# Feed-forward products of 512 columns, head sums in two rounded halves, three moved waits and three TensorE modulation sums in a one-core block of four layers

## The chip, the cores and the metric

The kernel is one program on one core of a Trainium2 chip. The metric is the device time of one execution in microseconds (us). Engines are named as in the profile: PE is TensorE, PEld its weight loads, DVE is VectorE, ACT is ScalarE, POOL is GpSimd, SP is the engine that issues most of the DMAs.

## What is computed

T = 256 tokens of D = 1024 features pass an HGRN2 layer, a forgetting-attention (FoX) layer, a sparse attention beside a pooling mixer ("ev"), a stick-breaking attention ("od"), and a feed-forward step behind each of the last two. What the change touches, cut from the reference:

```python
def _ada(c, w, b):
    return jax.nn.silu(c) @ w + b
...
        shift, scale, gate = jnp.split(_ada(c, mod_w[l], mod_b[l]), 3, axis=-1)
        h = _rms(x, norm_g[l]) * (1.0 + scale[:, None]) + shift[:, None]
...
    k = _rms(k, k_norm_g).transpose(0, 2, 1, 3)
...
    q = _rms(q.reshape(bsz, s, B_HEADS, HEAD_DIM), q_norm_g).transpose(0, 2, 1, 3)
...
def swiglu(h, w1, w3, w2):
    return (jax.nn.silu(h @ w1) * (h @ w3)) @ w2
```

All inputs are float32. `c` is one vector of 1024, the feed-forward width is 2816, there are 16 heads of 128 in the first two layers.

## The kernel before, in words

**Weights as a stream.** `weight_pieces` (L51) lists every weight matrix as pieces of 1 MB in the order of use. SP loads piece n into slot n % 3 of `raw` (three slots), waiting first for the release of piece n - 3 (`raw_use`). A piece gives two halves of 128 x 1024 numbers. ACT's `advance` (L1336) rounds each half to `w_hi`, DVE's `advance` (L1703) writes the rest `raw - w_hi` to `w_lo`; both rings have four places, so a half is split once PE has used the half four before it. Products are then three passes in a rounded format: high weights by high activations (`act_hi`), high weights by low activations (`act_lo`), low weights by high activations.

**PE's own order.** `features` (L680) makes 24 products of 256 columns for a half: eight times two that load the same high weights (L684, L685), then eight with the low weights (L688). `out_half` (L735 on) makes 12 products of 512 columns (L749, L750, L754). Results go to PSUM "units", four banks in turn; `open_unit` waits until ACT or DVE has read the unit four before. Before it reads a unit, an engine calls `unit_of`, which first calls `advance` up to three halves beyond that unit, and only then waits for the unit:

```python
            def unit_of(stage, i):
                u = FIRST[stage] + i
                advance(unit_half[u] + NSPLIT - 1)
                dve.wait_ge(unit_ready, u + 1)
                return unit_bank(u)
```

**Start.** The modulations are 16 blocks m of 512 columns, each in two halves q of four row blocks. The first eight halves (m = 0 to 3) are the first eight pieces. For each, DVE's `mod_sum` (L1785) multiplies four 128 x 512 tiles by a column of silu(c) and adds them to `acc` (L1795, L1797); PE's `mod_columns` (L819) adds `acc` over the partitions with four one-column float32 products (L829), `mod_take` writes the shift or scale. `x` is loaded behind piece 3; ACT makes its root mean square, DVE a diagonal of it, PE's `norm` (L802, products at L813) turns x, ACT and DVE write `act_hi` and `act_lo`. The first projection follows.

**Norms of heads.** For each of eight "k" and eight "q" units, ACT squares the bank (L1505), PE sums the squares over partitions with one float32 product by a matrix of ones (`head_square_sums`, L952, product at L959), ACT makes the inverse root (L1512, L1513), DVE multiplies. `head_square_sums(n)` stands behind the projection of unit n + 1. POOL splits layer norm outputs (L566, L568) and head outputs (L542, L545).

**ev.** ACT reads the values' unit with `unit_of("ev_v", 0)` (L1589 copies it); PE turns them (L1106), multiplies the pooled features by `pool_w`, which is a piece of the stream (L1116), then makes the logits (L1131). DVE meanwhile chooses 64 keys per query.

**od.** DVE copies the last keys with `take_keys(3)` behind head 10 (L2207, copy at L2177); PE's first product of the output projection uses that bank's group and waits for the copy.

**Feed-forward** (L1186, L1646, L2153). For each pair i of 11 pairs of 128-column blocks: two `w1` halves and two `w3` halves by `features`, gate and up of one block in the two halves of one bank, then (for pair i - 2) two `w2` halves by `out_half`. ACT makes silu of the gate part (L1651), DVE multiplies (L2158) and splits.

Of the kernel before, what the change touches and what calls it, by code (L numbers as in the profile page):

```python
# [8 lines left out]
ACT = mybir.ActivationFunctionType  # L9
F32 = mybir.dt.float32  # L10
# [40 lines left out]
def weight_pieces():  # L51
# [10 lines left out]
    for n in range(16):  # L62
        pieces.append(("kv", n))
        if 1 <= n <= 4:
# [3 lines left out]
    pieces += [("ev_qi", 0), ("ev_small", 0), ("ev_u", 0), ("ev_u", 1), ("ev_q", 0), ("ev_q", 1), ("ev_kv", 0),  # L68
               ("pool_w", 0)]
# [18 lines left out]
def units():  # L88
# [25 lines left out]
    add("up0", "v" * FC)  # L114
# [8 lines left out]
    add("up1", "v" * FC)  # L123
# [3 lines left out]
def build(nc, a, const, mask, out):  # L127
# [7 lines left out]
    with ExitStack() as ctx:  # L135
# [13 lines left out]
        act_hi = sb("act_hi", [P, 16, T], F32R)  # L149
        act_lo = sb("act_lo", [P, 16, T], F32R)  # L150
# [87 lines left out]
        fb_in = sem("forget_bias_in")  # L238
        c_turned, rows_turned, cols_ready = sem("c_turned"), sem("rows_turned"), sem("cols_ready")
        silu_c_ready = sem("silu_c_ready")  # L240
        unit_ready = sem("unit_ready")
# [31 lines left out]
        for n, piece in enumerate(PIECES):  # L273
            kind = piece[0]
            first_half[n] = len(HALVES)
            if kind in ("mod", "pool_w"):
                continue
# [55 lines left out]

        half_use = {}
        unit_half = {}
        raw_use = {}
        for n, piece in enumerate(PIECES):
            if piece[0] == "mod":
                raw_use[n] = (mod_summed, 2 * piece[1] + piece[2] + 1)
            elif piece[0] != "pool_w":  # L340
                raw_use[n] = (lo_done, first_half[n + 1])
# [18 lines left out]
        for name in ("sig_ready ln_ready scan_ready exp_ready spread_ready spread_exp kin_ready "  # L360
                     "out_hi ot_split fx_split ds_split sb_split kst_turned kst_copied att_ready att_masked even_states state_ready state_saved o_ready "
                     "osq_ready osq_hi osq_lo ossq_ready ossq_read orstd_ready o_used ot_ready "
                     "hsq_ready hssq_ready hrstd_ready "
# [5 lines left out]
                     "up_silu g_full g_hi sb_far sb_z sb_ln sb_soft sb_lo sb_log sb_exp sb_o sb_out"  # L369
# [14 lines left out]
        def piece_dma(n):  # L384
# [21 lines left out]
            if kind == "pool_w":  # L406
                return by_k(s[:, 0:4 * P], 4), a["ev_pool_w_2"][0].rearrange("g c d -> c g d")
# [36 lines left out]
        h_r = work[:, 1024:2048].rearrange("p (b n) -> p b n", b=2)  # L444
        f_a, f_b = work[0:HA, 2048:2048 + T], work[0:HA, 2304:2304 + T]
# [17 lines left out]
        pooled = big[:, 1, 2656:2656 + 4 * T].rearrange("p (g t) -> p g t", g=4)  # L463
        score = big[:, 3, 0:S3]
# [19 lines left out]
        g_full = work[:, 512:1024].rearrange("p (b t) -> p b t", b=2)  # L484

# [37 lines left out]
        def _(pool):  # L523
# [3 lines left out]
            pool.wait_ge(mod_summed, 8)  # L527
# [35 lines left out]
            for u in range(4):  # L563
# [6 lines left out]
            for h in range(HA):  # L570
                if h == KD:
                    pool.wait_ge(unit_ready, FIRST["q"] + 8)
                split_output(h, o_full[:, h % 2, :], st("fx_out"), st("fx_split"), fox_chunk(h))
# [1684 lines left out]
```

## Time and profile before

| | |
|---|---|
| median of 3 runs | 1276.47 us (1275.19 to 1277.43) |
| the profiled execution's own time | 1274.47 us |
| its span | 1272.7 us |
| PE busy | 1203.4 us, 95% of the span |
| DVE, ACT, POOL busy | 791.8, 622.7, 135.0 us |
| moved by DMA | 219.93 MB, 173 GB/s on average |
| mean granted TensorE clock | 0.992 of 2.4 GHz |

A row of an engine's timeline gives the start, the duration, the engine, the line and the operands. On PE the ends are modelled and successive products overlap, so the pace is read from start to start. A float32 product stands as two rows; the rounded format as one.

### The profile page before, as it was taken

Reading aid. Unit: us, or ns where it says so; the run is one execution under the profiler, and the core shown is the slowest. Engines: PE = TensorE matmul, PEld = TensorE weight load, DVE = VectorE, ACT = ScalarE, POOL = GpSimd, SP = SyncE. Lnnn points to the kernel's source line nnn. Section 1 sums busy time; section 2 is a strip of 40 time slices with the busy share of each in tenths; the row PEclk is TensorE's granted clock in tenths of the full one; section 3 lists DMA queues with packets and bytes.
Section 4 is the critical chain, followed back from the end, with each engine's and each line's share of the span. In section 5 each row is a group of like instructions: output and inputs, shape, how many; then the busy total and the mean of one; then the engine's idle time right before and its main releaser. Section 6 shows DMA issues by size and latency. Waiting matters only on the chain.

```text
span 1272.7 us, 21012 instructions
## 1 busy us (share of the span) xinstructions
PE 1203.4 (95%) x8565; PEld 1109.3 (87%) x8565; DVE 791.8 (62%) x1253; ACT 622.7 (49%) x980; POOL 135.0 (11%) x175
## 2 busy tenths in 40 slices
PE   2999998999989999999999889999999988999998
PEld 2999998988788999887789679999989976999997
DVE  6887998766586453555558755555554645655554
ACT  2457623455456454555355664444454655444442
POOL 0200000055030000021105010000000433000000
PEclk9899999999999999999999999999999989999999
DMA  9996779802557466332442435555645324555552
GB/s 323 297 318 197 231 249 308 273 1 87 183 169 242 138 203 192 100 100 100 141 132 76 165 117 185 195 176 189 198 135 164 115 86 133 166 193 174 196 176 90
DMA packets 164960, 219.93 MB, mean 173 GB/s; under 512 B 5884, under 2 KB 135840, under 8 KB 164864
## 3 DMA queue, kind: packets, MB, share of 16 engines
q1 hardware_dynamic: 163840, 216.69, 52.6%
q0 software_dynamic: 1024, 1.90, 0.5%
q8 instruction: 68, 1.11, 0.4%
q14 instruction: 28, 0.23, 0.1%
HBM read 217.53 MB, written 1.05 MB: 172 GB/s over the span
## 4 chain that ended last, share of the span: by engine, by line
PE 72%; DVE 13%; DMA 7%; ACT 5%; issue 2%; SPq 0%; ACTq 0%; DVEq 0%
PE ps L684 11%; PE ps L688 11%; PE ps L685 11%; PE ps L749 6%; PE ps L750 5%; PE ps L754 5%; DMA raw_weights<-in_a_w_in 5%; DVE w_lo L1715 4%; PE ps L727 3%; PE ps L723 3%; PE ps L722 3%; DVE acc L1797 2%; ACT w_hi L1346 2%; PE ps L893 1%; PE ps L992 1%
## 5 line engine op out<-in xcount | busy, mean ns | idle before, releaser
L1715 DVE TENSOR_TENSOR w_lo<-raw_weights,w_hi 128x1024 fp32r<-128x1024 f32 x348 | 428.1, 1241 | 270.7 <-ACT w_hi L1346 269.2
L1346 ACT ACTIVATE w_hi<-raw_weights 128x1024 fp32r<-128x1024 f32 x348 | 362.7, 1056 | 373.8 <-PE ps L688 96.9
L684 PE MATMUL ps<-act_hi,w_hi 128*128 128x256 f32 x1632 | 407.5, 287 | 4.2 <-ACT w_hi L1346 4.0
L685 PE MATMUL ps<-act_lo,w_hi 128*128 128x256 f32 x1632 | 399.9, 283 | 0.0
L684 PEld LDWEIGHTS ps<-act_hi,w_hi 128*128 128x128 f32 x1632 | 312.3, 191 | 11.8 <-issue 8.8
L685 PEld LDWEIGHTS ps<-act_lo,w_hi 128*128 128x128 f32 x1632 | 312.6, 192 | 3.3 <-issue 2.6
L688 PE MATMUL ps<-act_hi,w_lo 128*128 128x256 f32 x1632 | 229.3, 283 | 0.7 <-DVE w_lo L1715 0.6
L688 PEld LDWEIGHTS ps<-act_hi,w_lo 128*128 128x128 f32 x1632 | 210.4, 192 | 1.4 <-DVE w_lo L1715 1.4
L749 PE MATMUL ps<-w_hi,act_hi 128*128 128x512 f32 x328 | 130.9, 399 | 4.7 <-issue 3.3
L750 PE MATMUL ps<-w_hi,act_lo 128*128 128x512 f32 x328 | 129.1, 394 | 0.0
L754 PE MATMUL ps<-w_lo,act_hi 128*128 128x512 f32 x328 | 89.7, 392 | 0.1
L1797 DVE SCALAR_TENSOR_TENSOR acc<-raw_weights,small,acc 128x512 f32<-128x512 f32 x112 | 84.2, 752 | 5.1 <-DMA raw_weights<-in_mod_w 1.6
L722 PE MATMUL ps<-w_hi,act_hi 128*128 128x256 f32 x320 | 80.5, 288 | 1.8 <-ACT w_hi L1346 1.8
L723 PE MATMUL ps<-w_hi,act_lo 128*128 128x256 f32 x320 | 79.7, 286 | 0.0
L749 PEld LDWEIGHTS ps<-w_hi,act_hi 128*128 128x128 f32 x328 | 62.2, 190 | 19.7 <-issue 4.5
L754 PEld LDWEIGHTS ps<-w_lo,act_hi 128*128 128x128 f32 x328 | 62.1, 189 | 13.7 <-DVE w_lo L1715 0.6
L750 PEld LDWEIGHTS ps<-w_hi,act_lo 128*128 128x128 f32 x328 | 62.3, 190 | 12.0
L722 PEld LDWEIGHTS ps<-w_hi,act_hi 128*128 128x128 f32 x320 | 62.2, 194 | 2.5 <-issue 2.0
L723 PEld LDWEIGHTS ps<-w_hi,act_lo 128*128 128x128 f32 x320 | 62.2, 195 | 0.5 <-issue 0.5
L542 POOL CAST act_hi<-work 128x256 fp32r<-128x256 f32 x44 | 24.7, 562 | 286.0 <-DVE work L2012 218.9
L604 POOL TENSOR_TENSOR work_rounded<-work,work_rounded 128x384 fp32r<-128x384 f32 x16 | 22.7, 1419 | 280.7 <-DVE work_rounded L2204 280.7
L1651 ACT ACTIVATE work<-ps 128x256 f32<-128x256 f32 x44 | 16.9, 385 | 68.3 <-PE ps L688 68.2
(262 smaller groups left out, 1392.0 us busy)
## 6 DMA issues: line engine op xcount, KB each, us to landing
raw_weights<-in_ffn_w SPq DMA_DIRECT2D x66, 1024.0 KB, 5.1
raw_weights<-in_a_w_in SPq DMA_DIRECT2D x32, 1024.0 KB, 6.2
raw_weights<-in_mod_w SPq DMA_DIRECT2D x24, 1024.0 KB, 5.8
raw_weights<-in_kv_w SPq DMA_DIRECT2D x16, 1024.0 KB, 5.8
raw_weights<-in_b_w_in SPq DMA_DIRECT2D x16, 1024.0 KB, 5.5
raw_weights<-in_od_w_qkv SPq DMA_DIRECT2D x12, 1024.0 KB, 5.2
raw_weights<-in_kv_mod_w SPq DMA_DIRECT2D x8, 1024.0 KB, 5.5
raw_weights<-in_a_w_out SPq DMA_DIRECT2D x8, 1024.0 KB, 4.9
```

The costliest lines, as they stand in the source:

```text
L684: pe.matmul(dst, wh[:, k, :], act_hi[:, base + k, :], start=(k == 0), stop=False)
L685: pe.matmul(dst, wh[:, k, :], act_lo[:, base + k, :], start=False, stop=False)
L688: ins = pe.matmul(dst, wl[:, k, :], act_hi[:, base + k, :], start=False, stop=(k == KD - 1))
L722: pe.matmul(dst, act_hi[:, base + k, tok], wh[:, k, :], start=(k == 0), stop=False)
L723: pe.matmul(dst, act_lo[:, base + k, tok], wh[:, k, :], start=False, stop=False)
L727: ins = pe.matmul(dst, act_hi[:, base + k, tok], wl[:, k, :], start=False, stop=(k == KD - 1))
L749: pe.matmul(dst, act_hi[:, chunk, tok], wh[:, cols_], start=first, stop=False)
L750: pe.matmul(dst, act_lo[:, chunk, tok], wh[:, cols_], start=False, stop=False)
L754: ins = pe.matmul(dst, act_hi[:, chunk, tok], wl[:, cols_], start=False, stop=last)
L1346: act.activation(half_view(w_hi, s), HALVES[s][2], ACT.Copy).then_inc(hi_done, 1)
L1715: dve.tensor_tensor(half_view(w_lo, s), HALVES[s][2], half_view(w_hi, s).bitcast(F32), ALU.subtract).then_inc(lo_done, 1)
L1797: ins = dve.scalar_tensor_tensor(out=acc[:, m % 2, :], in0=w[:, k, :], scalar=c, in1=acc[:, m % 2, :], op0=ALU.mult, op1=ALU.add)
```

## The change

- The feed-forward's `w1` and `w3` halves (all but the first `w1` pair of a layer) use a new `wide_features`: `act_hi` and `act_lo` are now one tensor, and one product of 512 columns takes the high weights once by both. A half fills a whole bank, high sums in columns 0 to 255, the low sums in 256 to 511. ACT copies the low part out, DVE adds the high part to it. There are four units for a pair in place of two.
- The sums of squares of the sixteen k and q units are made from two rounded halves: ACT squares the bank twice, POOL writes the difference, PE makes two products in the rounded format.
- Three waits are moved: `pool_w` leaves the stream and is loaded by a DMA of POOL's; the copy of the "ev" values and the copy of the last "od" keys wait for their unit without `advance` ahead of it.
- Halves (0, 1), (1, 1) and (3, 1) of the modulations are summed by PE from the raw weights, 16 one-column float32 products each; the slot of such a piece is released by `mod_cols`, when PE is through with the whole block. `norm(0)` is moved ahead of `mod_columns(2)`, the DMA of `x` ahead of that of piece 3, and DVE's order at the start is written out. ACT's first norm waits for `eps_written`.

```diff
-    pieces += [("ev_qi", 0), ("ev_small", 0), ("ev_u", 0), ("ev_u", 1), ("ev_q", 0), ("ev_q", 1), ("ev_kv", 0),
-               ("pool_w", 0)]
+    pieces += [("ev_qi", 0), ("ev_small", 0), ("ev_u", 0), ("ev_u", 1), ("ev_q", 0), ("ev_q", 1), ("ev_kv", 0)]
...
-    add("up0", "v" * FC)
+    add("up0", "aavv" + "v" * (2 * FC - 4))
...
+        BY_TENSOR = ((0, 1), (1, 1), (3, 1))
...
-            if piece[0] == "mod":
-                raw_use[n] = (mod_summed, 2 * piece[1] + piece[2] + 1)
+            if piece[0] == "mod" and piece[1:] in BY_TENSOR:
+                raw_use[n] = (mod_cols, piece[1] + 1)
+            elif piece[0] == "mod":
+                raw_use[n] = (mod_summed, sums_up_to(*piece[1:]))
...
+            def low_squares(n):
+
+                pool.wait_ge(st("hsq_hi"), n + 1)
+                if n >= 1:
+                    pool.wait_ge(st("hssq_ready"), n if n < 8 else n - 1)
+                pool.tensor_tensor(sq_lo(n), h_sq[:, n % 2, :], sq_hi(n).bitcast(F32), ALU.subtract)\
+                    .then_inc(st("hsq_lo"), 1)
+
+            for n in range(8):
+                low_squares(n)
+                if 1 <= n <= 4:
+                    split_self(n - 1)
...
+            def wide_features(bank, s, base):
+
+                wh, wl = by_k(half_flat(w_hi, s)), by_k(half_flat(w_lo, s))
+                both = bank.rearrange("p (j t) -> p j t", j=2)
+                for k in range(KD):
+                    pe.matmul(both, wh[:, k, :], act_both[:, :, base + k, :], start=(k == 0), stop=False,
+                              skip_group_check=True)
+                wait_lo(s)
+                for k in range(KD):
+                    ins = pe.matmul(bank[:, 0:T], wl[:, k, :], act_hi[:, base + k, :], start=False, stop=(k == KD - 1),
+                                    skip_group_check=True)
...
+                if (m, 1) in BY_TENSOR:
+                    n = AT[("mod", m, 1)]
+                    wait_loaded(pe, n)
...
+                    for c in range(4):
+                        for k in range(4):
+                            pe.matmul(bank[:, c:c + 1], w[:, k, c * P:(c + 1) * P], silu_c[:, 4 + k:5 + k],
+                                      start=(c == 0 and k == 0), stop=False, skip_group_check=True)
+                    pe.wait_ge(mod_summed, sums_up_to(m, 1))
...
-            mod_columns(2)
             norm(0)
+            mod_columns(2)
             mod_columns(3)
...
+                if count < 16:
+                    pe.matmul(square_bank(count), mat, sq_hi(count), start=True, stop=False)
+                    pe.matmul(square_bank(count), mat, sq_lo(count), start=False, stop=True)\
+                        .then_inc(st("hssq_ready"), 1)
+                    return
...
+                    for kind in ("w1", "w1", "w3", "w3")[0 if i else 2:]:
+                        bank = open_unit(f"up{layer}")
+                        s = next_half(kind)
+                        close_unit(wide_features(bank, s, SELF), s)
+                        used(s)
...
-            bank = unit_of("ev_v", 0)
+            act.wait_ge(unit_ready, FIRST["ev_v"] + 1)
+            bank = unit_bank(FIRST["ev_v"])
...
+                    low_half(gate_sum[:, c % 2, :], gate_unit(c), "gate_low")
+                    wait_read(act, f"up{layer}", gate_unit(c))
+                    wait_read(act, f"up{layer}", up_unit(c - 2))
+                    act.activation(silu_a[:, c % 2, :], gate_sum[:, c % 2, :], ACT.Silu).then_inc(st("up_silu"), 1)
+                    if c % 2 == 1:
+                        up_low(c - 1)
+                        up_low(c)
...
+                        dve.tensor_tensor(gate_sum[:, d % 2, :], bank[:, 0:T], gate_sum[:, d % 2, :], ALU.add)\
...
+                    dve.tensor_tensor(up_sum[:, c % 2, :], bank[:, 0:T], up_sum[:, c % 2, :], ALU.add)\
...
-                            take_keys(3)
+                            dve.wait_ge(unit_ready, FIRST["od_k3"] + 1)
+                            dve.tensor_copy(odk[:, 6:8, :], unit_bank(FIRST["od_k3"]).rearrange(
+                                "p (h t) -> p h t", h=2)).then_inc(unit_free["v"], 1)
```

PE at the start of the program, before (`mod_columns` 0, 1 and 2 at L829, then `norm(0)` at L813; names in brackets are semaphores it waits for):

```order
L838 MATMUL ps<-cst_matrices,work 128x120 [waits rows_a_in]
L829 MATMUL ps<-cst_matrices,acc 128x1 [waits mod_piece_summed]
L829 MATMUL ps<-cst_matrices,acc 128x1 x3
L829 MATMUL ps<-cst_matrices,acc 128x1 [waits mod_piece_summed]
L829 MATMUL ps<-cst_matrices,acc 128x1 x3
L829 MATMUL ps<-cst_matrices,acc 128x1 [waits mod_piece_summed,mod_cols_read]
```

The same place now:

```order
L909 MATMUL ps<-cst_matrices,work 128x120 [waits rows_a_in]
L887 MATMUL ps<-small,raw_weights 128x1 [waits silu_c_ready,raw1_loaded]
L887 MATMUL ps<-small,raw_weights 128x1 x15
L891 MATMUL ps<-cst_matrices,acc 128x1 [waits mod_piece_summed]
L891 MATMUL ps<-cst_matrices,acc 128x1 x3
L887 MATMUL ps<-small,raw_weights 128x1 [waits silu_c_ready,raw0_loaded]
L887 MATMUL ps<-small,raw_weights 128x1 x15
L891 MATMUL ps<-cst_matrices,acc 128x1 [waits mod_piece_summed]
L891 MATMUL ps<-cst_matrices,acc 128x1 x3
L869 MATMUL ps<-big,x 128x128 [waits rstd_diagonal_done]
```

Sixteen raw products stand ahead of the four old ones in `mod_columns(0)` and (1), and `norm(0)` has moved ahead of the third. SP, the same stretch now (behind the first three pieces and the rows of vectors: `x`, then pieces 3 to 7, the `a_in` pieces 8 and 9 and piece 10):

```order
L1395 DMA x<-in_x 128x2x1024
L1392 DMA raw_weights<-in_mod_w 128x4x512 [waits mod_piece_summed]
L1392 DMA raw_weights<-in_mod_w 128x4x512 [waits mod_cols_ready]
L1392 DMA raw_weights<-in_mod_w 128x4x512 [waits mod_piece_summed]
L1392 DMA raw_weights<-in_mod_w 128x4x512 [waits mod_cols_ready]
L1392 DMA raw_weights<-in_mod_w 128x4x512 [waits mod_piece_summed]
L1392 DMA raw_weights<-in_a_w_in 128x8x256 [waits mod_piece_summed] x2
L1392 DMA raw_weights<-in_mod_w 128x4x512 [waits mod_cols_ready]
```

Pieces 4, 6 and 10 now wait for PE's column sums. DVE around the last keys' copy in "od", before:

```order
L2202 SCALAR_TENSOR_TENSOR work<-ps,work 128x384 [waits sb_log,sb_ln]
L2204 SCALAR_TENSOR_TENSOR work_rounded<-ps,work 128x384
L1715 TENSOR_TENSOR w_lo<-raw_weights,w_hi 128x1024 [waits half_hi_written] x2
L2177 COPY big<-ps 128x512 [waits unit_ready]
L2202 SCALAR_TENSOR_TENSOR work<-ps,work 128x384 [waits sb_log,sb_ln]
```

and now:

```order
L2321 SCALAR_TENSOR_TENSOR work<-ps,work 128x384 [waits sb_log,sb_ln]
L2323 SCALAR_TENSOR_TENSOR work_rounded<-ps,work 128x384
L2327 COPY big<-ps 128x512 [waits unit_ready]
L2321 SCALAR_TENSOR_TENSOR work<-ps,work 128x384 [waits sb_log,sb_ln]
L2323 SCALAR_TENSOR_TENSOR work_rounded<-ps,work 128x384
```

The two splits are no longer ahead of the copy.

## Rows read from the trace of the kernel before

**Rows 1.** The page: busy time, share of the span, instructions.
```profile
PE 1203.4 (95%) x8565; PEld 1109.3 (87%) x8565; DVE 791.8 (62%) x1253; ACT 622.7 (49%) x980; POOL 135.0 (11%) x175
```
**Rows 2.** PE's timeline in the first feed-forward: starts of halves.
```profile
850.63 0.28 PE L684 MATMUL ps<-act_hi,w_hi 128*128 128x256 f32 x1
...
853.51 0.40 PE L749 MATMUL ps<-w_hi,act_hi 128*128 128x512 f32 x1
...
856.26 0.39 PE L749 MATMUL ps<-w_hi,act_hi 128*128 128x512 f32 x1
...
858.98 0.28 PE L684 MATMUL ps<-act_hi,w_hi 128*128 128x256 f32 x1
```
**Rows 3.** One pair's stretch: length, busy by engine, clock, DMA share, GB/s.
```profile
845.00:862.00 17.00, 17.00 (x123) 16.04 (x122) 9.47 (x12) 6.91 (x8) 0.00 (x0) 1.00 0.57 186
```
**Rows 4.** Groups of 760 to 940 us: busy, mean ns, idle before.
```profile
L2158 DVE TENSOR_TENSOR work<-ps,work 128x256 f32<-128x256 f32 x22 | 9.4, 426 | 15.5 <-ACT work L1651 15.5
...
L1651 ACT ACTIVATE work<-ps 128x256 f32<-128x256 f32 x22 | 8.5, 385 | 34.1 <-PE ps L688 34.1
```
**Rows 5.** PE's timeline around one sum of squares in k.
```profile
365.92 1.02 PE L959 MATMUL ps<-work,cst_matrices 128*128 128x512 f32 x2
...
366.90 0.28 PE L685 MATMUL ps<-act_lo,w_hi 128*128 128x256 f32 x1
```
**Rows 6.** ACT and PE around the second sum of k.
```profile
374.12 0.58 ACT L1505 ACTIVATE work<-ps 128x512 f32<-128x512 f32 x1
...
374.75 1.12 PE L959 MATMUL ps<-work,cst_matrices 128*128 128x512 f32 x2 [2.03 <-ACT work L1505]
```
**Rows 7.** POOL's subtraction of 512 columns: ns min/median/max, where.
```profile
L568 POOL TENSOR_TENSOR act_lo<-big,act_hi x4: 1298/1565/2172, 354.2 to 362.5; 128x512 fp32r<-128x512 f32 x4
```
**Rows 8.** DVE's weight splits while POOL works, and after.
```profile
359.75 3.74 DVE L1715 TENSOR_TENSOR w_lo<-raw_weights,w_hi 128x1024 fp32r<-128x1024 f32 x2 [0.74 <-ACT w_hi L1346]
...
367.34 2.36 DVE L1715 TENSOR_TENSOR w_lo<-raw_weights,w_hi 128x1024 fp32r<-128x1024 f32 x2
```
**Rows 9.** ACT and PE around the first sum of q.
```profile
512.29 0.60 ACT L1505 ACTIVATE work<-ps 128x512 f32<-128x512 f32 x1 [1.76 <-PE ps L688]
...
514.97 1.02 PE L959 MATMUL ps<-work,cst_matrices 128*128 128x512 f32 x2
```
**Rows 10.** PE, DVE and PE in "ev".
```profile
705.49 0.44 PE L1106 MATMUL ps<-cst_matrices,big 128*128 128x128 f32 x2 [3.38 <-ACT big L1589]
...
707.04 0.74 DVE L1956 SCALAR_TENSOR_TENSOR big<-ps,cols,work 128x512 f32<-128x512 f32 x1
...
707.84 0.93 PE L1131 MATMUL ps<-big 64*128 64x128 f32 x8 [0.18 <-DVE big L1956]
```
**Rows 11.** DVE and PE in "od", and the clock of a stretch there.
```profile
1035.76 0.68 DVE L2177 COPY big<-ps 128x512 f32<-128x512 f32 x1
...
1036.54 0.77 PE L749 MATMUL ps<-w_hi,act_hi 128*128 128x512 f32 x1 [3.32 <-issue]
...
1041.80 0.35 PE L1256 MATMUL ps<-work_rounded,cst_matrices 128*128 128x256 f32 x1
...
1038.00:1040.00 2.00, 2.00 (x6) 1.61 (x5) 0.13 (x1) 0.00 (x0) 1.52 (x3) 0.50 0.49 201
```
**Rows 12.** PE's timeline at the start.
```profile
13.82 1.72 PE L829 MATMUL ps<-cst_matrices,acc 128*128 128x1 f32 x8
...
29.70 6.34 PE L813 MATMUL ps<-big,x 128*128 128x128 f32 x32
35.88 0.95 PE L829 MATMUL ps<-cst_matrices,acc 128*128 128x1 f32 x8
```
**Rows 13.** DVE at the start: one half's sum, then the wait for the next.
```profile
24.74 3.11 DVE L1797 SCALAR_TENSOR_TENSOR acc<-raw_weights,small,acc 128x512 f32<-128x512 f32 x4 [1.09 <-DMA raw_weights<-in_mod_w]
```
**Rows 14.** The page's DMA issues, and SP's timeline at the start.
```profile
raw_weights<-in_mod_w SPq DMA_DIRECT2D x24, 1024.0 KB, 5.8
...
13.46 10.58 SPq L1317 DMA_DIRECT2D raw_weights<-in_mod_w  x4
```

More of the change, by code:

```diff
@@ L275, in build @@
             first_half[n] = len(HALVES)
-            if kind in ("mod", "pool_w"):
+            if kind == "mod":
                 continue
@@ L332, in wait_read, with sums_up_to @@
             eng.wait_ge(unit_free[UNITS[u][1]], before(UNITS[u][1], u))
+        BY_TENSOR = ((0, 1), (1, 1), (3, 1))
+        def sums_up_to(m, q):
+            return sum((i, j) not in BY_TENSOR for i in range(m + 1) for j in range(2) if (i, j) <= (m, q))
         half_use = {}
@@ L1115, in _ @@
                     pe.wait_ge(st("ev_mixed"), g + 1)
-                    ins = pe.matmul(bank[:, j * T:(j + 1) * T], wp[:, g, :], mixed[:, g, :], start=True, stop=True)
+                    ins = pe.matmul(bank[:, j * T:(j + 1) * T], pool_w[:, g, :], mixed[:, g, :], start=True, stop=True)
                 close_unit(ins, half[0] - 1)
-            raw_use[n] = (unit_ready, unit[0])
             pair_rows = [slice(HD2 * e, HD2 * e + HD2) for e in range(2)]
@@ L1504, in square_unit @@
                     act.wait_ge(st("hssq_ready"), n - 1)
-                act.activation(h_sq[:, n % 2, :], bank, ACT.Square).then_inc(st("hsq_ready"), 1)
+                if n >= 16:
+                    act.activation(h_sq[:, n % 2, :], bank, ACT.Square).then_inc(st("hsq_ready"), 1)
+                else:
+                    if n == 8:
+                        act.wait_ge(self_lo, 4)
+                    act.activation(h_sq[:, n % 2, :], bank, ACT.Square)
+                    act.activation(sq_hi(n), bank, ACT.Square).then_inc(st("hsq_hi"), 1)
                 count[0] += 1
@@ L1827, in _ @@
             dve.wait_ge(cols_ready, 1)
-            for m in range(1, 4):
-                if m == 3:
-                    rstd_diagonal(0, 0)
-                    rstd_diagonal(0, 1)
-                mod_sum(m, 0)
-                mod_sum(m, 1)
-                mod_take(m - 1)
+            mod_sum(1, 0)
+            mod_take(0)
+            rstd_diagonal(0, 0)
+            rstd_diagonal(0, 1)
+            mod_sum(2, 0)
+            mod_sum(2, 1)
+            mod_take(1)
+            mod_sum(3, 0)
+            mod_take(2)
             advance(0)
```

133 lines of the change are left out of this document (89 added, 44 removed).

## The prediction

> **What bounds the kernel now.** The page comes first: PE is busy for 95% of the span, DVE for 62%, ACT for half [rows 1]. Since the ends of products are modelled, the pace has to be read from starts in PE's timeline. In a feed-forward, half follows half without a gap [rows 2], and a stretch of 17 us there holds 9.5 us of DVE and 6.9 us of ACT [rows 3]. So PE's own pace is the bound almost everywhere, and the time changes by PE's work, or by the places where PE stands still. Of these I looked for the ones that the edits touch: the start, the sums of squares, "ev" and "od".
>
> **The wide products.** The 24 products of 256 columns of a half last from 850.63 to 853.51, 2.88 us, 0.120 us each. Twelve of 512 columns last from 856.26 to 858.98, 2.72 us, 0.2267 us each [rows 2]. Two narrow ones thus cost 0.240 us and one wide one 0.2267: each product carries about 13 ns beside its columns. A half has eight pairs, and 42 halves in each of two layers become wide: 84 x 8 = 672 pairs x 13.3 ns = **-9.0 us**. Added are, for a pair of blocks, four copies on ACT (0.385 us, the price of the silu) and four additions on DVE (0.426 us, the price of the multiplication) [rows 4]: ACT goes from 6.9 to 8.4 and DVE from 9.5 to 11.2 of 17 us [rows 3]. PE opens a bank four units later, which is a whole pair's gate or up products and two `w2` halves away, over 8 us, so I cost the hand-overs at nothing; if they were late, PE would wait in `open_unit`. The bounds: -17.9 us, if a wide product cost its 512 columns at 2.4 GHz and nothing else (0.2133 us), which no row shows, and nothing, if the two separate blocks of `act_both` stream no faster than two products. I stay with the row of the same width.
>
> The Trainium skill (TensorE: Matmul & The Clock Gate, section Back-to-back issue gap) gives a warm product a fixed cost of 2.5 ns beside its columns. By it the 672 pairs would save 1.7 us in place of 9.0; the trace's 0.120 and 0.2267 us speak against it, and the sum goes by them.
>
> **The sums of squares.** The float32 sum and the first product behind it take 366.90 - 365.92 = 0.98 us, less 0.12 for that product: 0.86 us [rows 5]. Two rounded products of 512 columns take 0.45 [rows 2]. The gain of 0.40 us is there sixteen times, -6.4 us; in the q part they now stand between float32 products, and I take 0.1 us off for each of seven changes of format: **-5.7 us**. The chain ahead of the sum is longer: ACT squares twice (0.48 us more from start to start) and POOL subtracts (1.3 to 2.2 us [rows 7]). Where does PE notice? It asks for a sum one whole unit (5.8 us) after the unit's end, except at two places. At the second sum of k, ACT is late (it waited for a DMA): it squares at 374.12 and PE, 2 us idle, starts at 374.75 [rows 6]. Then the second square ends near 375.2, POOL near 376.6: 1.9 us later. Against it works that POOL no longer splits layer norm outputs while DVE makes the first weight splits, which cost 3.74 us for two in place of 2.36 [rows 8]; with it works that these POOL instructions now fall where DVE sums modulations, and slow those. I take **+1.5 us**, between -2.4 (only the relief) and +7 (four splits and eight subtractions each hold DVE for 0.7 us at a place where it sets the next load). At the first sum of q the square starts at 512.29 and PE needs it at 514.97 [rows 9]; the new chain ends at 512.8 + 0.6 + 1.6 = 515.0, and the last sum of q stands behind two head splits on POOL: **+0.5 us** for both (0 to 1.5).
>
> The Trainium skill (SBUF — State Buffer, section SBUF: two separate sides) says that a POOL instruction and a DVE instruction with two SBUF inputs exclude each other for their whole length. By it each of the eight subtractions could hold DVE for its 1.6 us, 13 us of DVE; the trace agrees in kind (1.4 us more for two splits).
>
> **The three waits.** In "ev" PE stands 3.38 us before it turns the values at 705.49. But its next step, the logits at 707.84, waits for DVE's normed keys, started at 707.04 [rows 10], and DVE is busy without a gap with the choice of keys ahead of them. The wait is removed and the next ends at the same time: **0** (between -3.4 and 0). In "od" the copy of the keys stands behind two splits; it starts at 1035.76, and PE begins at 1036.54 after 3.32 us. It then runs at the lower clock (granted 0.50, the 1.2 GHz level): the twelve products last to 1041.80, 5.26 us in place of 2.72 [rows 11]. PE came free at 1036.54 - 3.32 = 1033.2 and had filled the bank before; without the splits the copy (0.68 us) ends at about that time. The splits that PE needs for its next product were made earlier, so nothing else is late there. The 3.4 us and the 2.5 us of the slow clock both go: **-5.9 us** (-3 if another wait of a few us takes its place). `pool_w` outside of the stream lets the "ev" output weights come earlier, where no wait of PE ended on them: 0.
>
> **The start.** Here the change costs. A one-column float32 product is two rows: eight rows take 1.72 us at 13.82, so 0.21 us a row; at 35.88, after PE had worked on for some time, 0.95 us for eight, 0.10 a row [rows 12]. The granted clock reads 1.00 there, but the pace is that of the lower level. Sixteen raw products are 32 rows, 6.7 us slow or 3.4 fast, and PE can start them at 13.8 only, behind the rows of vectors. Then the column sums of m = 0 end at 22.2 (slow; before, at 13.82 + 1.72 = 15.5), and piece 4, which SP sent at 13.46 [rows 14], leaves at 22.3 and lands 5.8 us later [rows 14], at 28.1. DVE saves three sums of 3.1 us [rows 13], but waits for the pieces. Following the slots: column sums of m = 1 at 30.6, `norm(0)` (6.2 us slow) to 36.9, sums of (2, 0) and (2, 1) to 34.3, piece 6 landed at 36.5 and piece 7 at 39.7 (186 GB/s at a DMA share of 0.57 [rows 3] make 3.2 us a piece when several are under way), its raw products to 46.4, the last four to 48.1. Before, that point was 35.88 + 0.95 = 36.8: +11.3 us if all is slow. All fast, with loads of 5.0 us: 36.0, and the first projection, half speed before, is fast as well, -3.3 us. If PE gets to the upper level 7 us after it starts, as it did in `norm(0)`, and loses it while it waits for piece 7, the same steps give 21.4 for m = 0, 25.7 for m = 1, piece 7 at 36.9 and the last column sums at 45.3, +8.5; as part of that may be fast again, I take **+8.0 us**. `x` arriving earlier serves nothing, since its diagonal waits for `mod_take(0)`.
>
> **The sum.** -9.0 - 5.7 + 1.5 + 0.5 - 5.9 + 0 + 8.0 = -10.6 us on 1274.47 us, the profiled execution's own time, so 1263.9; that execution lies 2.0 us under the median of the runs, and against the median of 1276.47 it is **1265.9 us**.
>
> **The rivals.** (a) The start costs little or gains, because the raw products find PE at the upper clock or the loads have slack that I don't see: for it, the three DVE sums saved; against it, the slow rows at 13.82. With -3.3 to +2 us there in place of +8.0 it gives 1254.6 to 1259.9, say 1257. (b) POOL and DVE hinder one another in k and PE starves at each unit: +7 in place of +1.5, 1271.4. (c) The wide product saves only 2.5 ns, the skill's rule named above; as a mechanism, the 13 ns is a cost of switching banks that stays: -1.7 in place of -9.0, 1273.2. (d) Slower: the moving operand of two blocks, 16 KB apart, breaks the overlap with the next weight load in `wide_features`. It decides from 10.6 / 672 = 0.0158 us more a product, that is from 0.2425 us. A weight load takes 1109.3 / 8565 = 0.130 us on average [rows 1]; if it were not hidden, a wide product would take 0.2133 + 0.130 = 0.343 us, 0.116 more, and the time 1265.9 + 78 = 1344. Against it: the twelve products of `out_half` change weights at each and read 0.2267 [rows 2]. (e) The waits are not repaired and new ones eat the gains in "od" too: 1274 to 1278.
>
> **How the numbers follow.** A measurement of this kernel can tell 0.2%, 2.6 us, from no change. My forecast has 0.58, (a) 0.20, (b) 0.08, (c) 0.05, (d) 0.04, (e) 0.05. Faster holds the first four, 0.91; (e) is within 0.2%, 0.05; (d) slower, 0.04. The start's own bounds (-3.3 to +11.3) reach from 1254.6 to 1269.2; with (b) and most of (c) the range is 1255 to 1273, leaving out (d), (e) and the far end of (a).
>
> **What would show it.** In the changed profile: starts of the wide products 0.227 us apart, a half in 2.80 us or less and a pair of blocks in 16.7; sums of squares 0.45 us; PE's stand ahead of the turned values gone and one of about 3.5 us ahead of the first logits in its place; the first "od" output product right behind the weighted values, clock 1.00; at the start 32 rows of raw products from 13.8 to 20.5 and piece 4 sent after 20 us; the first projection starting 5 to 10 us later than before. It is wrong if the first projection starts before 40 us, if a wide product takes 0.24 us or more, or if PE waits for POOL at more than two sums.

## The result, and the profile after

The changed kernel takes **1272.6 us** (median of seven runs), the kernel before 1277.4 (seven runs). The ratio is 0.9962, 95% interval 0.9945 to 0.9979: about 4.8 us faster, where 10.6 were forecast. The time lies at the upper edge of the range, 1255 to 1273. One of the seven executions, the profiled one, was a slower one at a lower granted clock (1315.65 us, 0.949), so every row below is of the second profile of the same kernel (run e1_same, own time 1272.63 us, span 1270.8), and the ratios and the medians of the experiments leave such executions out.

The page's busy row and its row of the granted clock:

```profile
PE 1211.7 (95%) x7989; PEld 1096.9 (86%) x7989; DVE 818.0 (64%) x1325; ACT 658.1 (52%) x1080; POOL 161.6 (13%) x192
...
PEclk9899999999999999999999999999999999999999
```

PE has 576 instructions fewer than before and is still busy for 8 us longer [rows 1], while the span shrank by 1.9 us. Busy time on PE is modelled and overlapping, so it does not decide; starts do. This table is made from starts of products in five traces: for each stage the us from the mark that ends the stage before it to its own mark. "Projection" is the first product of the projection behind a norm; the last mark alone is an end, that of the last product.

```
stage (its end mark)                        before  changed  no start  no wide  no squares
start, to the first projection               39.45    46.94     39.08    49.81       47.60
first and second part, to norm(1)           307.29   307.86    304.45   306.88      307.25
norm(1), to its projection                    6.78     6.78      6.77     6.79        6.78
k, to its eighth sum of squares              62.68    65.62     63.18    64.63       63.13
v and on, to q's first sum                   98.77    98.38     98.38    98.38       98.76
q, to its eighth sum                         78.19    75.42     75.42    75.42       78.19
heads, to norm(2)                            55.26    55.54     55.51    55.49       55.28
ev up to its last sum of squares             52.68    52.67     52.65    52.67       52.68
ev, values and logits, to norm(3)            44.38    45.92     45.83    46.44       44.36
norm(3), to its projection                    5.48     6.62      5.48     6.66        6.72
first feed-forward, to norm(4)              187.53   183.72    183.73   187.53      183.73
norm(4)                                       4.65     4.65      4.65     4.65        4.64
od, to norm(5)                              132.17   126.38    126.37   126.38      126.39
norm(5)                                       6.58     7.35      6.77     5.48        6.76
second feed-forward, to the last end        186.98   183.18    183.16   186.98      183.18
sum                                        1268.87  1267.03   1251.43  1274.19     1265.45
```

Read the first two columns. The two feed-forwards give 3.81 and 3.80 us, "od" 5.79, q 2.77. The start takes 7.49, k 2.94, "ev" 1.54, the third and the fifth norm 1.14 and 0.77. The first and second part take 0.57 and the heads 0.28. The sum is -1.84 us. Medians differ by 4.8, since the profiled execution of before was a short one (1274.47 against 1277.43); the stages show where time went, the medians how much.

**The start.** PE's timeline (start, us, engine, line, operation, operands, count, idle time before with its releaser), then SP's:

```profile
13.57 6.84 PE L887 MATMUL ps<-small,raw_weights 128*128 128x1 f32 x32
20.27 1.84 PE L891 MATMUL ps<-cst_matrices,acc 128*128 128x1 f32 x8
21.98 6.97 PE L887 MATMUL ps<-small,raw_weights 128*128 128x1 f32 x32
28.81 1.84 PE L891 MATMUL ps<-cst_matrices,acc 128*128 128x1 f32 x8
30.52 5.77 PE L869 MATMUL ps<-big,x 128*128 128x128 f32 x32
...
38.41 4.20 PE L887 MATMUL ps<-small,raw_weights 128*128 128x1 f32 x32 [1.34 <-issue]
42.48 1.84 PE L891 MATMUL ps<-cst_matrices,acc 128*128 128x1 f32 x8
46.94 0.58 PE L710 MATMUL ps<-act_both,w_hi 128*128 128x256 f32 x1 [2.62 <-DVE work L1854]
```
```profile
22.15 0.92 SPq L1392 DMA_DIRECT2D raw_weights<-in_mod_w  x2
30.68 0.92 SPq L1392 DMA_DIRECT2D raw_weights<-in_mod_w  x2
```

Each raw half is 32 rows; the first two groups cost 6.7 and 6.8 us, 0.21 us a row, and only the third is faster, 4.07 us. Pieces 4 and 5 leave from 22.15 on, where piece 4 had left at 13.46 [rows 14]; pieces 6 and 7 leave from 30.68 on. Before, eight rows a block was all that PE had to do here [rows 12]. The length of this stage is not fixed: with the same instructions in it, it takes 46.94, 49.81 and 47.60 us in three of the traces (changed, no wide, no squares in the table).

**The feed-forward.** Starts of wide halves in PE's timeline, and a stretch of 17 us (columns as in [rows 3]):

```profile
853.58 2.00 PE L739 MATMUL ps<-act_both,w_hi 128*128 128x512 f32 x8
855.42 1.12 PE L743 MATMUL ps<-act_both,w_lo 128*128 128x256 f32 x8
856.37 2.00 PE L739 MATMUL ps<-act_both,w_hi 128*128 128x512 f32 x8
858.21 1.12 PE L743 MATMUL ps<-act_both,w_lo 128*128 128x256 f32 x8
859.16 2.00 PE L739 MATMUL ps<-act_both,w_hi 128*128 128x512 f32 x8
```
```profile
841.00:858.00 17.00, 17.00 (x92) 14.65 (x91) 10.95 (x17) 8.57 (x13) 0.00 (x0) 1.00 0.57 188
```

A half takes 856.37 - 853.58 = 2.79 us in place of 2.88 [rows 2], eight wide products of it 1.84, 0.230 each. ACT works 8.57 us and DVE 10.95 of 17, and PE has no idle time.

**k.** ACT, DVE, POOL and PE around the fourth sum of squares:

```profile
395.57 1.06 ACT L1420 ACTIVATE w_hi<-raw_weights 128x1024 fp32r<-128x1024 f32 x1 [5.41 <-DMA raw_weights<-in_kv_w]
396.54 0.58 ACT L1585 ACTIVATE work<-ps 128x512 f32<-128x512 f32 x1
397.01 0.59 ACT L1586 ACTIVATE big_rounded<-ps 128x512 fp32r<-128x512 f32 x1
397.46 1.22 DVE L1821 TENSOR_TENSOR w_lo<-raw_weights,w_hi 128x1024 fp32r<-128x1024 f32 x1
...
397.68 2.13 POOL L601 TENSOR_TENSOR big_rounded<-work,big_rounded 128x512 fp32r<-128x512 f32 x1 [4.97 <-ACT big_rounded L1586]
...
399.86 0.79 PE L1034 MATMUL ps<-big_rounded,cst_matrices 128*128 128x512 f32 x1 [2.96 <-POOL big_rounded L601]
```

The chain reads from top to bottom. ACT waits 5.41 us for a load before it can split a weight half, and only then squares. Before, PE would begin its float32 sum some 0.6 us after the square began [rows 6]; now a second square and 2.13 us of POOL stand between. PE waits 2.96 us. The waits of PE for POOL in k (total, times, longest) are these two and no more, the other one of 2.31 us at the second sum:

```profile
PE ps L1034 <- POOL big_rounded L601: 5.3, 2, 3.0
```

The stage is 2.94 us longer, and the waits are not all of it. From sum to sum, the way to the first sum is 0.69 us longer, that from the third to the fourth 2.74 and that from the fourth to the fifth 1.21; the other five are 0.15 to 0.39 shorter each. The first and the last of these losses go with the clock. These are stretches of the first products of k and of the products behind the fourth sum, and then the first products of k before (columns as in [rows 3]):

```profile
361.60:365.60 4.00, 4.00 (x21) 4.00 (x22) 3.86 (x8) 3.52 (x8) 0.00 (x0) 0.59 0.00 0
...
399.80:403.80 4.00, 3.94 (x18) 3.75 (x19) 3.91 (x3) 3.97 (x6) 3.92 (x4) 0.57 0.76 216
```
```profile
353.50:357.50 4.00, 3.98 (x33) 4.00 (x34) 3.86 (x8) 3.58 (x8) 3.83 (x4) 1.00 0.02 4
```

Behind the fourth sum the way to the next takes 7.82 us; in this trace it takes 6.32 where the clock stays at 1.00 (second to third sum), so the 1.2 GHz level costs 1.50 us there.

**ev.** PE's timeline, then the clock of two stretches:

```profile
713.01 1.13 PE L1193 MATMUL ps<-big 128*128 128x256 f32 x4 [1.70 <-DVE big L2066]
715.94 0.93 PE L1207 MATMUL ps<-big 64*128 64x128 f32 x8 [1.80 <-DVE big L2066]
717.20 0.68 PE L805 MATMUL ps<-w_hi,act_both 128*128 128x512 f32 x1 [0.34 <-DVE act_both L2213]
```
```profile
714.00:717.00 3.00, 1.07 (x9) 0.52 (x8) 2.97 (x6) 1.78 (x3) 0.00 (x0) 1.00 0.26 31
717.00:721.00 4.00, 3.80 (x10) 3.01 (x11) 3.90 (x15) 1.87 (x8) 0.00 (x0) 0.57 0.59 239
```

The 3.38 us stand ahead of the turned values [rows 10] has gone. The logits start at 715.94, 8.10 us later than before, and everything ahead of "ev" stood 8.11 later: the wait moved on, as forecast, though in two parts, 1.70 us ahead of the second pair of pooled products and 1.80 ahead of the logits. What was not forecast is the row behind it: the clock granted over the first output weights is 0.57, most of it at the 1.2 GHz level, and the twelve products take 4.51 us (717.20 to 721.71) in place of about 2.94 (709.12 to 712.06 before).

**od.** PE around the first output product, and the clock of a stretch there:

```profile
1039.82 0.39 PE L1347 MATMUL ps<-work,big 128*64 128x128 f32 x4
1040.23 0.47 PE L805 MATMUL ps<-w_hi,act_both 128*128 128x512 f32 x1
```
```profile
1036.00:1040.00 4.00, 4.00 (x38) 3.56 (x34) 1.58 (x3) 3.49 (x7) 0.88 (x1) 1.00 0.12 49
```

The first output product follows the weighted values without a stand, at the 2.4 GHz level, and the next group starts 2.84 us later, where it took 5.26 [rows 11].

### The profile page after: what moved, and what is told of

It is laid out like the page before. It is cut to its first block, busy times and chain, and to the rows that moved or that the text cites. A ratio compares the mean times of both kernels' runs of the same rounds, so it can differ in the third digit from the quotient of the medians.

```text
span 1313.8 us, 20254 instructions
## 1 busy us (share of the span) xinstructions
PE 1256.0 (96%) x7989; PEld 1134.3 (86%) x7989; DVE 823.1 (63%) x1325; ACT 658.1 (50%) x1080; POOL 156.1 (12%) x192
## 4 chain that ended last, share of the span: by engine, by line
PE 79%; DVE 10%; ACT 5%; DMA 5%; issue 1%; SPq 0%; POOL 0%; ACTq 0%; DVEq 0%
PE ps L739 12%; PE ps L743 6%; PE ps L727 6%; PE ps L731 6%; PE ps L728 6%; PE ps L805 5%; PE ps L806 5%; PE ps L810 5%; DVE w_lo L1821 3%; DMA raw_weights<-in_a_w_in 3%; PE ps L783 3%; PE ps L779 3%; PE ps L778 3%; PE ps L964 2%; DVE acc L1905 2%; ACT w_hi L1420 2%
## 5 line engine op out<-in xcount | busy, mean ns | idle before, releaser
L1821 DVE TENSOR_TENSOR w_lo<-raw_weights,w_hi 128x1024 fp32r<-128x1024 f32 x348 | 432.9, 1255 | 246.9 <-ACT w_hi L1420 245.2
L727 PE MATMUL ps<-act_both,w_hi 128*128 128x256 f32 x960 | 242.2, 290 | 2.8 <-ACT w_hi L1420 2.5
L728 PE MATMUL ps<-act_both,w_hi 128*128 128x256 f32 x960 | 236.4, 284 | 0.0
L727 PEld LDWEIGHTS ps<-act_both,w_hi 128*128 128x128 f32 x960 | 184.6, 192 | 9.0 <-issue 6.5
L728 PEld LDWEIGHTS ps<-act_both,w_hi 128*128 128x128 f32 x960 | 184.8, 193 | 1.7 <-issue 1.4
L739 PE MATMUL ps<-act_both,w_hi 128*128 128x512 f32 x672 | 167.8, 392 | 0.0
L739 PEld LDWEIGHTS ps<-act_both,w_hi 128*128 128x128 f32 x672 | 121.9, 189 | 22.5
L731 PE MATMUL ps<-act_both,w_lo 128*128 128x256 f32 x960 | 135.4, 284 | 0.2 <-DVE w_lo L1821 0.2
L805 PE MATMUL ps<-w_hi,act_both 128*128 128x512 f32 x328 | 131.5, 401 | 1.3 <-POOL act_both L570 1.0
L806 PE MATMUL ps<-w_hi,act_both 128*128 128x512 f32 x328 | 130.0, 396 | 0.0
L731 PEld LDWEIGHTS ps<-act_both,w_lo 128*128 128x128 f32 x960 | 124.5, 193 | 0.6 <-DVE w_lo L1821 0.6
L743 PEld LDWEIGHTS ps<-act_both,w_lo 128*128 128x128 f32 x672 | 91.7, 190 | 6.5
L743 PE MATMUL ps<-act_both,w_lo 128*128 128x256 f32 x672 | 93.7, 282 | 0.0
L810 PE MATMUL ps<-w_lo,act_both 128*128 128x512 f32 x328 | 89.7, 393 | 0.1
L778 PE MATMUL ps<-w_hi,act_both 128*128 128x256 f32 x320 | 78.6, 283 | 3.3 <-ACT w_hi L1420 3.3
L779 PE MATMUL ps<-w_hi,act_both 128*128 128x256 f32 x320 | 78.5, 283 | 0.0
L805 PEld LDWEIGHTS ps<-w_hi,act_both 128*128 128x128 f32 x328 | 62.6, 191 | 16.5 <-POOL act_both L570 2.1
L810 PEld LDWEIGHTS ps<-w_lo,act_both 128*128 128x128 f32 x328 | 62.4, 191 | 13.9 <-DVE w_lo L1821 0.6
L806 PEld LDWEIGHTS ps<-w_hi,act_both 128*128 128x128 f32 x328 | 62.7, 191 | 12.1
```

What stands on the lines that cost most here:

```text
L727: pe.matmul(dst, wh[:, k, :], act_hi[:, base + k, :], start=(k == 0), stop=False)
L728: pe.matmul(dst, wh[:, k, :], act_lo[:, base + k, :], start=False, stop=False)
L731: ins = pe.matmul(dst, wl[:, k, :], act_hi[:, base + k, :], start=False, stop=(k == KD - 1))
L739: pe.matmul(both, wh[:, k, :], act_both[:, :, base + k, :], start=(k == 0), stop=False, skip_group_check=True)
L743: ins = pe.matmul(bank[:, 0:T], wl[:, k, :], act_hi[:, base + k, :], start=False, stop=(k == KD - 1), skip_group_check=True)
L778: pe.matmul(dst, act_hi[:, base + k, tok], wh[:, k, :], start=(k == 0), stop=False)
```

## The experiments

Four runs, on one chip, beside runs of the kernel before there (median 1276.81 us). Times are medians.

**e1_same: the changed kernel again.**

> The changed kernel once more, for a profile at the full clock and three more pairs of times. Both theories: 1272.6 us, 0.996 of before. In the first profile of it (at a lower clock in parts) the first full pair of rounded products (L727) starts at 57.19, where before it started at 47.83, so the start costs 9.4 us. Theory 1 (the sizes of the forecast hold elsewhere but for a few us): wide products 0.2267 us apart, pairs of blocks 16.7 us, sums of squares 0.45 us, no stand ahead of the last keys of od; then 14 us are gained behind the start. Theory 2 (one term behind the start fails altogether): one stretch, the feed-forwards, the sums of k and q, or ev and od, is as long as before.

Measured: 1272.65 us, ratio 0.9957 (0.9932 to 0.9983), its profile shown above. Both theories hold a part: the pace of wide products, the sums in q and the end of the stand in "od" came as sized, and one stretch behind the start, k, is longer than before (65.6 against 62.7 us). So is "ev". The start costs 7.5 us in this profile, not 9.4, and behind it 9.3 us are gained, not 14.

**e2_no_start: all sixteen half modulations on DVE, the old order.**

```diff
-        BY_TENSOR = ((0, 1), (1, 1), (3, 1))
+        BY_TENSOR = ()
...
+                if n == 3:
                     sp.dma_start(x[:, :, :], a["x"][0].rearrange("(t p) n -> p t n", p=P)).then_inc(x_in, 16)
...
-            norm(0)
             mod_columns(2)
+            norm(0)
             mod_columns(3)
...
-            mod_sum(1, 0)
-            mod_take(0)
...
+            for m in range(1, 4):
+                if m == 3:
+                    rstd_diagonal(0, 0)
+                    rstd_diagonal(0, 1)
+                mod_sum(m, 0)
+                mod_sum(m, 1)
+                mod_take(m - 1)
```

> The change without its start: all sixteen half modulations summed on DVE, x loaded after piece 4, norm(0) behind the third column sums, DVE's old order. Theory 1 (the 9.4 us of the start are a plain delay of everything behind it): the first full pair of products back at 47.8, time 1272.6 - 9.4 = 1263. Theory 2 (the later start is partly made up behind it, as the queue of loads is then further ahead): 1266 to 1270.

Measured: **1259.4 us**, ratio 0.9854 (0.9829 to 0.9878). Undoing the start gives 13.2 us back, more than either theory had, and neither says why. The profiled execution is 15.6 us of span under e1_same, 2.4 of which is that this execution was the shortest of its four runs. By the table, 7.86 us lie before the first projection; 3.41 in the first and second part; 2.44 in k; 1.14 and 0.58 in the third and fifth norm.

Do the stages behind the start pay for later loads? SP's first weight loads behind the start, in e1_same and then in e2_no_start:

```profile
44.35 0.37 SPq L1392 DMA_DIRECT2D raw_weights<-in_mod_w  x1
46.00 0.37 SPq L1392 DMA_DIRECT2D raw_weights<-in_a_w_in  x1
```
```profile
34.48 0.37 SPq L1392 DMA_DIRECT2D raw_weights<-in_mod_w  x1
38.14 0.37 SPq L1392 DMA_DIRECT2D raw_weights<-in_a_w_in  x1
```

The first of them is 9.87 us later, but the next one 7.86, just as much as PE's first projection. In the first part e1_same does fall back: counted from the first projection, its 480th product starts at 67.7 us, against 65.6 in e2_no_start and 65.7 before. It makes most of that up, and at norm(1) it is 0.57 us behind the kernel before and 3.41 behind e2_no_start. The other 2.84 lie between two kernels that both have the old start (307.29 and 304.45 us in this stage), so the new start is not their cause, and no run shows what is.

In k the loads are not later at all. Counted from the start of k, SP sends the loads of k's weights at -27.7, -22.2, -11.4, 12.4, 17.8 and 28.4 us in e1_same and at -27.7, -22.2, -11.4, 12.3, 17.8 and 28.5 in e2_no_start; the square of the fourth sum starts at 34.96 and 34.87. What differs comes behind it. The same place in e2_no_start:

```profile
386.32 1.27 POOL L601 TENSOR_TENSOR big_rounded<-work,big_rounded 128x512 fp32r<-128x512 f32 x1 [6.37 <-ACT big_rounded L1587]
386.49 2.18 DVE L1822 TENSOR_TENSOR w_lo<-raw_weights,w_hi 128x1024 fp32r<-128x1024 f32 x1
...
387.64 0.50 PE L1034 MATMUL ps<-big_rounded,cst_matrices 128*128 128x512 f32 x1 [0.89 <-POOL big_rounded L601]
```

In e1_same DVE's weight split began 0.22 us ahead of POOL's subtraction, the split took 1.22 us and POOL 2.13; here POOL began 0.17 us ahead, took 1.27, and the split took 2.18. That is 0.86 us of PE's wait. The rest is mostly the clock: here the 1.2 GHz level follows the stand at the second sum, and PE comes 1.1 us later to the fourth, waits that much less, and goes on at 1.00 behind it.

```profile
371.70:375.70 4.00, 3.99 (x19) 3.85 (x20) 3.69 (x4) 2.55 (x4) 1.81 (x2) 0.57 0.39 125
```

PE's waits for POOL fall from 5.3 to 2.8 us, and that is the 2.4 us of k. e3_no_wide has the new start and reaches its fourth sum 37.32 us behind the start of k, e2_no_start without it at 37.34. The two norms differ by the clock, as told below. So in these profiles 7.9 us are seen to be the start's own. As that stage took 46.9 to 49.8 us in three profiles and 39.08 without the edit, up to 10.7 of the 13.2 may be; the cause of the rest stays open.

**e3_no_wide: the feed-forwards as before.** The edit takes out the units table's `"aavv" + "v" * (2 * FC - 4)`, `wide_features`, the four copies and the four additions, and makes `act_hi` and `act_lo` two tensors again:

```diff
-                    for kind in ("w1", "w1", "w3", "w3")[0 if i else 2:]:
-                        bank = open_unit(f"up{layer}")
-                        s = next_half(kind)
-                        close_unit(wide_features(bank, s, SELF), s)
-                        used(s)
+                    for j in range(2 if i else 0):
+                        s = next_half("w1")
+                        used(s, features(banks[j][:, 0:T], s, SELF))
+                    for j in range(2):
+                        s = next_half("w3")
+                        features(banks[j][:, T:2 * T], s, SELF).then_inc(unit_ready, 1)
...
```

> The change with the feed-forward blocks as before (two narrow products for each gate and up block of weights, no copies, no additions). Theory 1 (13.3 ns a pair of products, hand-overs hidden): 9.0 us longer than the changed kernel, 1281.6. Theory 2 (2.5 ns a pair): 1.7 us longer, 1274.3. Theory 3 (the pace gains 9.0 us but new hand-overs take half of it back): 1277.

Measured: 1280.38 us, ratio 1.0027 (1.0016 to 1.0038), 7.7 us above e1_same. By stage it is 3.81 and 3.80 us, and 84 halves times 0.09 us are 7.6. Theory 1 holds with a size of 7.6 in place of 9.0; the 1.7 us of theory 2 and the hand-overs of theory 3 are out.

**e4_no_squares: sixteen float32 sums, POOL's old order.**

```diff
-            def split_self(u):
-
+            for u in range(4):
                 pair = slice(2 * u, 2 * u + 2)
...
-            for n in range(8):
-                low_squares(n)
-                if 1 <= n <= 4:
-                    split_self(n - 1)
...
-                    pe.matmul(square_bank(count), mat, sq_hi(count), start=True, stop=False)
-                    pe.matmul(square_bank(count), mat, sq_lo(count), start=False, stop=True)\
-                        .then_inc(st("hssq_ready"), 1)
...
+                act.activation(h_sq[:, n % 2, :], bank, ACT.Square).then_inc(st("hsq_ready"), 1)
```

> The change with the sixteen float32 sums of squares of k and q as before (and the splits of the second norm ahead of the head splits on POOL as before). Theory 1 (0.40 us a sum less 2.0 us of chain and changes of format): 3.7 us longer than the changed kernel, 1276.3. Theory 2 (the longer chain through ACT and POOL makes PE wait about as long as it saves): 1272.6, with idle time of PE ahead of the sums in the changed kernel that this one does not have.

Measured: 1272.33 us, ratio 0.9963 (0.9945 to 0.9982): no difference from e1_same that these runs can tell. Theory 1, 3.7 us longer, is out, theory 2 holds. The table says how: q is 2.77 us longer without the change, seven intervals of 0.396 each, so the gain per sum is what was forecast; k is 2.49 us shorter without it, though it has to pay for eight slow sums too. With 0.38 more in the stage between and 0.26 less among the heads, the rounded sums are worth 0.4 us in these profiles. PE's wait for the second sum, in this run:

```profile
382.68 1.12 PE L1004 MATMUL ps<-work,cst_matrices 128*128 128x512 f32 x2 [1.20 <-ACT work L1546]
```

It waits here as well, since ACT is late behind a load either way, but 1.20 us in place of 2.31, and 0.37 in place of 2.96 at the fourth, and the granted clock reads 1.00 behind both. The way to the first sum is 0.68 us longer than before here too, at a granted clock of 0.57 in its first 4 us, so that loss does not come from the rounded sums. The run shows one thing more. Its "ev" has the same two stands of PE, and yet the clock behind them stays at 1.00:

```profile
717.00:721.00 4.00, 3.66 (x22) 2.59 (x20) 3.93 (x14) 2.11 (x9) 0.00 (x0) 1.00 0.64 253
```

With it, its "ev" is 44.36 us, the same as before. Nothing in "ev" differs between the two kernels.

## Why the prediction was right and wrong

**The size was wrong, and the step that failed first of all is the sums of squares**: -3.7 us net were forecast for them and +0.1 came. Next to it stands the clock, for which the forecast had a term in "od" alone. The steps, in the forecast's order, against the table:

- *Wide products, -9.0.* They gave -7.6. A pair saves 11.3 ns, not 13.3: the forecast's 0.2267 us was the mean over twelve products of `out_half`, and eight wide ones take 1.84 us here, 0.230 each. The half of twelve products just ahead of the chosen one, 853.51 to 856.26 [rows 2], has 0.229 each, and the forecast's own other route, a half in 2.80 us in place of 2.88, would have given 84 x 0.08 = 6.7 us. The copies and additions stayed hidden, as costed. The rival of 2.5 ns a product (the Trainium skill, TensorE: Matmul & The Clock Gate, section Back-to-back issue gap) is out: two products made into one save 10 to 11 ns in these traces.
- *Sums of squares, -5.7, with +1.5 in k and +0.5 in q.* The gain per sum came, 0.39 us. From the last sum of k to the last of q 3.16 us were gained, and 0.28 lost among the heads. **In k the step failed**: PE waits for POOL at two sums, not one, 5.3 us in all where it had stood 2.0 before, and 1.5 us at the 1.2 GHz level follow the second of these stands. All eight sums of k gain nothing, and the stage is 2.9 us longer, 0.7 of which is the clock at its first products and not the sums. The forecast had looked for late places of ACT in the trace of before and found one, the second sum. The fourth, in the timelines of before:

```profile
387.60 0.58 ACT L1505 ACTIVATE work<-ps 128x512 f32<-128x512 f32 x1
...
388.92 1.02 PE L959 MATMUL ps<-work,cst_matrices 128*128 128x512 f32 x2
```

  From square to sum there are 1.32 us, 0.6 of them the square itself: a spare of 0.7 us, less than the 0.5 of the second square and the 1.3 to 2.2 of the subtraction that the forecast itself had put ahead of each sum. "It asks for a sum one whole unit after the unit's end, except at two places" was the sentence that failed.
- *"ev", 0.* The wait moved to DVE's keys exactly as forecast, and the edit still cost 1.5 us, through the clock. No term stood for it; between -3.4 and 0 its bounds left out a loss.
- *"od", -5.9.* It gave -5.8: the stand and the slow clock behind it are both gone.
- *The start, +8.0.* The first projection came 7.5 us later, the column sums of the fourth block ended at 44.3 (45.3 in the middle case), piece 4 left at 22.15 (22.3 forecast). The size is partly luck. The middle case had PE fast from the second group on and the column sums of m = 1 at 25.7; they ended at 30.6, as in the all-slow case. It had the last raw group slow, and that was the one that ran faster, 4.07 us in place of 6.7. **As a price of the start the term was too small**: undone, the start gives 13.2 us. The forecast ended the account at the first projection and treated the rest of the program as shifted. Of the 5.3 us beyond it, the profiles do not show a cause that belongs to the start.
- *Norms, k's first products, the stand behind the fourth sum, "ev": the clock.* The third norm is 1.1 to 1.2 us longer in three of the four kernels measured, with the transposes of x at the lower clock for a time (granted 0.50 from 755.2 to 757.2); in e2_no_start they ran at 1.00. The fifth norm takes 7.35 us at a granted clock of 0.54 (1077 to 1083), 5.48 in e3_no_wide at 1.00, and had taken 6.58 before at 0.72 (1076 to 1082). With 0.7 and 1.5 in k, 1.5 in "ev", 1.1 and 0.8 in the norms, 5.6 us of loss are stretches of PE at the lower level that ran at the upper one before, or longer at it. None was forecast.

The terms missed add up to the gap. In the profiles, wide 1.4, squares 3.8 (k and the heads with them), "ev" 1.5, norms 1.9, the first two parts 0.6, less 0.5 at the start and plus 0.1 in "od": 8.8 us between -10.6 and -1.8. Some 3 us of them do not appear in the medians, because the profile of before is of a short execution.

One agreement is partly chance. Without the start the forecast's terms are -18.6 us, and e2_no_start stands 17.4 below before in the medians and in the table (18.6 by its ratio). In its stages the wide products gave 1.4 us less and the squares 1.3 less than forecast, "ev" lost 1.5, and the first and second part gained 2.8 that no term explains. Likewise 1272.6 lies next to the times of the rivals (b), 1271.4, and (c), 1273.2, and is neither: PE did not starve at each unit, and the wide product saved 11.3 ns.

**The direction was right**: faster, and not the slow case (d). The signs for failure that the forecast named did not come either: the first projection started at 46.94, not before 40; the wide product took 0.230 us, not 0.24; PE waited for POOL at two sums, not more. Those signs tested the parts of which I was surest. A sign for the places where no term stood, such as the granted clock behind each stand of PE, was missing.

The rule on DVE and POOL (the Trainium skill, SBUF — State Buffer, section SBUF: two separate sides) agrees in kind with what k shows:

```profile
383.93 1.31 POOL L594 TENSOR_TENSOR act_both<-big,act_both 128x512 fp32r<-128x512 f32 x1
...
384.10 2.22 DVE L1821 TENSOR_TENSOR w_lo<-raw_weights,w_hi 128x1024 fp32r<-128x1024 f32 x1 [0.27 <-ACT w_hi L1420]
```

These are rows of e1_same. A weight split that takes 1.23 us alone takes 2.22 beside a POOL subtraction of 1.31 that began 0.17 us earlier: 0.99 more. At the fourth sum it is the other way round, and POOL is the one that takes longer, 2.13 us beside a split that began 0.22 us ahead of it. Here, there and in e2_no_start the one that began first kept its time. Of the 2.9 us in k this is not the main part; the chain ACT, POOL, PE and the clock behind its stand are.

**What stays open.** Which part of the start costs, the raw products or x and the order ahead of the pieces; why taking it out gives 13.2 us where 7.5 to 10.7 are seen at it; what the new start does to the kernel before alone; whether rounded sums in q only, with k as before, would save the 2.5 us of k; and whether the "ev" edit undone brings the clock back there. None of these was run. Of the kernels measured, the change without its start is the best: 1259.4 us against 1272.65 and 1276.81.

## What to carry to other kernels

Price an edit by taking it out, and not by its own stage alone: the start was forecast well at the first projection, and taken out it gave 13.2 us. Before the rest is put down to a cause, such as later loads, count each later stage's loads and waits from that stage's own start: in k they came at the same times with and without the new start. When an operation gets a longer chain ahead of it (here one instruction on ACT and one on POOL more), list for every occurrence the spare between the chain's last row and the consumer's start, and compare it with the addition; two tight occurrences of eight ate what eight shorter products gave. And after an edit that moves a stand of PE, read the clock of the products behind it, not only the stand.

## What was not expected of the hardware

A removed wait can cost time through the clock. Before, PE stood 3.38 us in one piece and the products behind ran at 1.00; now it stands 1.70 and 1.80 us with short work between and the next twelve products run at a granted clock of 0.50 to 0.57 in three of the four profiles (e1_same, e2_no_start, e3_no_wide), at 1.00 in the fourth, whose instructions there are the same. So it is not decided by the program alone, and its price, 1.5 us here and 2.1 in e3_no_wide, belongs into the bounds of every edit that moves a stand. The length of the stand does not tell it either: in k, stands of 2.31 us (e1_same) and 2.03 (before) were followed by 1.00, and stands of 1.96 (e2_no_start), 2.29 (e3_no_wide) and 2.96 (e1_same) by 0.57 over the next 4 us.

The raw one-column products ran at 0.21 us a row for the first 64 rows, from 13.57 on and with no idle time of PE in its timeline, and at 0.13 on average in the third group of 32. The granted clock reads 1.00 over the first two groups and 0.88 over the third, the faster one (columns as in [rows 3]):

```profile
14.00:20.00 6.00, 6.00 (x30) 6.00 (x30) 2.92 (x5) 4.37 (x14) 0.00 (x0) 1.00 0.52 195
20.00:30.00 10.00, 10.00 (x48) 10.00 (x48) 3.29 (x7) 0.00 (x0) 0.00 (x0) 1.00 0.61 211
38.40:42.40 4.00, 3.99 (x32) 4.00 (x32) 0.45 (x3) 1.06 (x2) 3.27 (x7) 0.88 1.08 341
```

At these one-column products the pace, not the clock's column, is what a forecast must be made from.
